# A hybrid attention and RWKV-7 block on eight cores: queries, gates and two output products in pairs of whole panels, turned once after their gated sum, and the mix product ahead of the memory keys

### What does this kernel compute?

```python
hn = rms_norm(h, norm_mix)
q, k, v, p_rwkv, gates = split(hn @ w_in)          # 1024, 256, 256, 3*1024+448, 2*2048
o_att  = window_sink_attention(rope(norm(q)), rope(norm(k)), v, sinks) @ w_att_o
o_rwkv = rwkv7_time_mix(p_rwkv, ...) @ w_rwkv_o    # r, k, v, decay, a, gate lora (g2)
g_att, g_rwkv = split(sigmoid(gates))
h = h + (g_att * o_att + g_rwkv * o_rwkv) @ w_mix_out
h = h + cross_attention(rms_norm(h), rms_norm(mem))   # xq, xk, xv, xo
h = h + swiglu(rms_norm(h))                           # ffn, out
```

### What was edited?

Queries, gates, `att_o` and `rwkv_o` are no longer computed with even and odd k in the two halves of a bank. Two panels of different features are used together, each half of the bank taking all k of its own 512 features, and the loads come in that order (`panel_at`). The sigmoid and the gated sum are done by tokens, and one turn of the sum (two banks, four transposes each) stands ahead of `mix`. The queries keep one turn of a whole bank. The receptance is treated likewise, and the gate's second low-rank product (`g2`) moves its weights and is turned, in place of 16 products with stationary weights. `mix` is followed by the four `xk` panels instead of being interleaved with them. VectorE's sum of the memory's squares is put behind the gated sum. The arithmetic and the bytes loaded are otherwise the same. The diff, cut to its core:

```diff
--- before
+++ after
...
 
 ORDER = (["lw", "la"] + ["k"] * 4 + ["w2a2"] + ["k"] * 4 + ["v"] * 8 + ["ak"] * 2 + ["av"] * 2
          + ["aq"] * 8 + ["xg"] * 2 + ["r"] * 8 + ["g2"] + ["gates"] * 32 + ["att_o"] * 8 + ["rwkv_o"] * 8
-         + (["mix"] * 4 + ["xk"]) * 4 + ["xv"] + ["xq"] * 4 + ["xv"] * 3 + ["xo"] * 4 + ["ffn"] * (2 * KF))
+         + ["mix"] * 16 + ["xk"] * XH + ["xv"] + ["xq"] * 4 + ["xv"] * 3 + ["xo"] * 4 + ["ffn"] * (2 * KF))
...
+RT = CH + 2
+PAIRED = ("aq", "gates", "att_o", "rwkv_o")
+COPIED = {"aq": 1, "xg": 2, "r": 2, "gl": 1} | {_m: NARROW[_m][0] for _m in ("mix", "xq", "xo", "ffn", "out")}
 CHUNK0 = {}
 _n = 0
-for _name, (_c, _k) in NARROW.items():
+for _name, _c in COPIED.items():
     CHUNK0[_name] = _n
     _n += _c
+def panel_at(i):
+    name = ORDER[i] if i < SHARED else "out"
+    if name not in PAIRED:
+        return i
+    rows = NARROW[name][1] // KW
+    c, n = divmod(AT_PANEL[name].index(i), 2 * rows)
+    return AT_PANEL[name][(2 * c + n % 2) * rows + n // 2]
...
+FILL_EVENTS = [(4, "xg_raw", 0), (4, "xg_raw", 1), (7, "xg", 0), (19, "xg_act", 0),
+               (28, "r_raw", 0), (28, "r_raw", 1), (30, "r", 0), (30, "r", 1), (30, "gl_raw", 0), (30 + KW, "gl", 0)]
+FILL_EVENTS += [(30 + KD * (_c + 1), "gates", _c) for _c in range(4)]
...
 
     n = FILLED[step]
-    return AT_PANEL["xg"][0] + (n // 2 if n <= 4 else 2 + (n - 4) // 3 if n < 28 else 10 + n // 32 + max(n - 32, 0) // 2)
+    if n <= 28:
+        return AT_PANEL["xg"][0] + min(n, 4) // 2 + max(n - 4, 0) // 6 * 2
+    return AT_PANEL["g2"][0] + n // 30 + max(n - 30, 0) // 4 * 2
...
+            def flat_turn(b, tokens_of, j):
+                at = b.rearrange("p (h f t) -> p f h t", h=2, t=CH)[:, j, :, :]
+                return tr(at, tokens_of[:, j * P:(j + 1) * P], ident)
+            def turn_whole(name, c):
+                n = CHUNK0[name] + c
+                b = use(f"{name}{c}")
+                pe.wait_ge(s["raw_out"], n + 1)
+                for j in range(NC // P):
+                    last = flat_turn(b[:, :], by_tokens[:, n % 2, :], j)
+                last.then_inc(s["turned"], 1)
...
+            def narrow_pairs(name, tokens, turn_before=None):
+                chunks, kd = NARROW[name]
+                for c in range(chunks // 2):
+                    b = use(f"{name}_raw{c}")
+                    for k in range(kd):
+                        if k % KW == 0:
+                            w = (take(), take())
+                        for n, q in enumerate(halves):
+                            last = mm(b[q, :], tokens(k), w[n][:, k % KW * NC:(k % KW + 1) * NC], start=k == 0,
+                                      stop=k == kd - 1)
+                            if k % KW == KW - 1:
+                                last.then_inc(s["panel_used"], 1)
+                        if k == KW - 1 and turn_before and not c:
+                            turn_whole(*turn_before)
+                        yield
+            def narrow(name, tokens, ready=None, turn_last=True):
...
-            all_of(narrow("aq", mine, turn_last=False))
-            def turn_shifted(dst, name, own):
-
-
-                b = use(dst)
-                n = CHUNK0[name] + own
-                width = 2 * P if name == "xg" else NC
+            all_of(narrow_pairs("aq", mine))
+            def turn_gate_input():
+                b = use("xg")
+                n = CHUNK0["xg"]
                 pe.wait_ge(s["raw_out"], n + 1)
-                for i in range(width // CH):
+                for i in range(2 * P // CH):
                     last = mm(b[halves[i % 2], i // 2 * (CH + 1) + 1:(i // 2 + 1) * (CH + 1)],
                               by_tokens[:, n % 2, i * CH:(i + 1) * CH], stack, start=True, stop=True)
                 last.then_inc(s["turned"], 1)
                 pe.wait_ge(s["raw_out"], n + 2)
-                pe.wait_ge(s["last_rows"], 1)
-                for i in range(width // P):
+                pe.wait_ge(s["last_rows"], 3)
+                for i in range(2):
                     last = mm(b[:, i * (CH + 1):i * (CH + 1) + 1], by_tokens[:, (n + 1) % 2, i * P:(i + 1) * P],
-                              last_rows[:, :], start=True, stop=True)
+                              last_rows[:, 2:3], start=True, stop=True)
+                last.then_inc(s["turned"], 1)
+            def turn_receptance():
+                n = CHUNK0["r"]
+                two = [split(use(f"r{m}")[:, 0:4 * RT], 4) for m in range(2)]
+                pair = lambda j: two[j // 2][:, j % 2 * 2:j % 2 * 2 + 2, :]
+                pe.wait_ge(s["raw_out"], n + 1)
+                for j in range(4):
+                    last = tr(pair(j)[:, :, 2:RT], by_tokens[:, n % 2, j * P:(j + 1) * P], ident)
+                last.then_inc(s["turned"], 1)
+                pe.wait_ge(s["raw_out"], n + 2)
+                for j in range(4):
+                    last = mm(pair(j)[:, :, 1], by_tokens[:, (n + 1) % 2, j * P:(j + 1) * P], last_rows[:, 0:2], start=True,
+                              stop=True)
                 last.then_inc(s["turned"], 1)
 
...
             def receptance():
 
-                for c in range(2):
-                    b = use(f"r_raw{2 * c}")
-                    for k in range(KD):
-                        if k % KW == 0:
-                            take()
-                        w = four_wide(at.n - 1)
-                        mm(b[halves[k % 2], :], mine(k), w[:, k % KW, :, :], start=k < 2, stop=k >= KD - 2)
-                        if k % 2:
-                            yield
-                        if k == KW - 1:
-                            b_ahead = use(f"r_raw{2 * c + 1}")
-                        if k % KW == KW - 1:
-                            for n in range(k - 3, k + 1):
-                                last = mm(b_ahead[quads[n % 4], :], ahead(n), w[:, n % KW, :, :], start=n < 4,
-                                          stop=n >= KD - 4)
-                            last.then_inc(s["panel_used"], 1)
-                            if k == KW - 1:
-                                if c:
-                                    turn_shifted("r0", "r", 0)
-                                else:
-                                    turn_shifted("xg", "xg", 0)
-                            yield
+                b = use("r_raw0")
+                for k in range(KD):
+                    if k % KW == 0:
+                        take()
+                        take()
+                        w = [four_wide(at.n - 2 + n) for n in range(2)]
+                    for n, q in enumerate(halves):
+                        mm(b[q, :], mine(k), w[n][:, k % KW, :, :], start=k == 0, stop=k == KD - 1)
+                    yield
+                    if k % 2:
+                        if k == 1:
+                            b_ahead = use("r_raw1")
+                        for n in range(4):
+                            m = k - 1 + n % 2
+                            last = mm(b_ahead[quads[n], :], ahead(m), w[n // 2][:, m % KW, :, :], start=k == 1,
+                                      stop=k == KD - 1)
+                            if k % KW == KW - 1 and n >= 2:
+                                last.then_inc(s["panel_used"], 1)
+                        if k == 1:
+                            turn_gate_input()
+                        yield
 
             def gate_lora():
 
                 w = take()
                 pe.wait_ge(s["xg_act"], 1)
-                b = use("g2")
-                for p in range(PAIRS):
-                    for k in range(2):
-                        last = mm(at64(b, p), w[:, k * RW + p * P:k * RW + (p + 1) * P], lg[:, k, 1:CH + 1], start=k == 0,
+                b = use("gl_raw0")
+                for k in range(2):
+                    for n, q in enumerate(halves):
+                        last = mm(b[q, :], lg[:, k, 1:CH + 1], w[:, k * RW + n * NC:k * RW + (n + 1) * NC], start=k == 0,
                                   stop=k == 1)
-                    if p == PAIRS - 1:
+                    if k:
                         last.then_inc(s["panel_used"], 1)
-                    if p == 3:
-                        turn_shifted("r1", "r", 2)
-                    if p % 2:
-                        yield
-
-            fillers = [gate_lora_in(), receptance(), gate_lora(), narrow("gates", mine),
-                       narrow("att_o", lambda k: oT[:, k, :], turn_last=False)]
+                        turn_receptance()
+                    yield
+            fillers = [gate_lora_in(), receptance(), gate_lora(), narrow_pairs("gates", mine, turn_before=("gl", 0)),
+                       narrow_pairs("att_o", lambda k: oT[:, k, :])]
 
...
             for rest in fillers:
                 all_of(rest)
             pe.wait_ge(s["y_final"], 1)
-            all_of(narrow("rwkv_o", lambda k: yq[:, k, :], turn_before=("att_o", 3), turn_last=False))
```

(161 more changed lines are left out.)

### What does the profiler show before the change?

How to read it: one execution, slowest core, us unless ns; L and a number is a source line. 1 busy time by engine, 2 the same in 40 slices (tenths; PEclk the granted TensorE clock), 3 DMA queues, 4 the chain that set the end, 5 groups by cost and what they waited for, 6 DMA issues and landing times.

```text
span 844.3 us, 14354 instructions; the slowest of 8 cores (820.5 to 844.3 us)
## 1 busy us (share of the span) xinstructions
PE 730.1 (86%) x6394; PEld 413.7 (49%) x6394; DVE 236.7 (28%) x360; ACT 177.2 (21%) x294; POOL 48.9 (6%) x46
## 2 busy tenths in 40 slices
PE   4999999999999999999999999998666576666665
PEld 3877879455665566555456677443122122221111
DVE  2849856774322222113440142200000000000000
ACT  4474844022412111011200111211000000000000
POOL 0445321000000000000000000000000000000000
PEclk9999999999988888888999999999999999999999
DMA  8975446998598977897999999999999999999995
GB/s 273 331 226 188 167 156 234 285 322 264 186 293 260 328 276 251 270 305 250 328 343 345 341 331 341 336 341 333 343 341 342 334 341 340 340 341 338 342 339 201
DMA packets 44396, 250.00 MB, mean 296 GB/s; under 512 B 3952, under 2 KB 4080, under 8 KB 17840
## 3 DMA queue, kind: packets, MB, share of 16 engines
q1 hardware_dynamic: 43744, 246.14, 87.0%
q0 software_dynamic: 448, 2.88, 1.2%
q10 hardware_dynamic: 144, 0.08, 0.0%
HBM read 248.83 MB, written 0.26 MB: 295 GB/s over the span
## 4 chain that ended last, share of the span: by engine, by line
PE 59%; DMA 33%; DVE 5%; ACT 1%; issue 1%; SPq 0%; ACTq 0%; DVEq 0%
PE st L491 22%; DMA ring<-in_panels 11%; PE mb L520 7%; PE st L463 6%; DMA MTT<-in_panels 4%; DMA vT<-in_panels 4%; DMA ring<-in_out_panels 4%; DMA hn<-in_panels 4%; DMA gates<-in_out_panels 4%; PE st L894 3%; PE st L549 2%; PE st L551 2%; PE st L550 2%; PE st L647 2%; PE st L474 2%; DMA hn<-in_x 2%
## 5 line engine op out<-in xcount | busy, mean ns | idle before, releaser
L491 PE MATMUL st<-ring,vecs 128*64 128x512 f32 x360 | 84.7, 600 | 27.0 <-DMA ring<-in_panels 26.5
L491 PE MATMUL st<-ring,hn 128*64 128x512 f32 x272 | 73.2, 674 | 0.0
L1664 DVE TENSOR_TENSOR chain<-st,vecs 128x256 f32<-128x256 f32 x11 | 4.7, 425 | 230.1 <-ACT vecs L1279 230.1
L491 PEld LDWEIGHTS st<-ring,vecs 128*64 128x64 f32 x360 | 24.4, 137 | 77.6 <-issue 47.4
L969 ACT ACTIVATE by_tokens<-st 128x512 f32<-128x512 f32 (+1 forms) x34 | 19.8, 583 | 177.0 <-PE st L491 173.5
L969 ACT ACTIVATE by_tokens<-st,rs 128x512 f32<-128x512 f32 x23 | 15.8, 687 | 193.3 <-PE st L491 193.3
L463 PE MATMUL st<-hn,ring 128*128 128x256 f32 (+1 forms) x256 | 44.8, 335 | 12.6 <-DMA ring<-in_panels 11.0
L549 PE MATMUL st<-whi,xhi 128*128 128x512 f32 x128 | 51.2, 400 | 2.4 <-DVE wlo L1333 1.8
L551 PE MATMUL st<-wlo,xhi 128*128 128x512 f32 x128 | 49.9, 390 | 0.0
L550 PE MATMUL st<-whi,xlo 128*128 128x512 f32 x128 | 49.9, 390 | 0.0
L474 PEld LDWEIGHTS st<-cst,by_tokens 128*64 128x64 f32 x816 | 34.8, 143 | 30.1 <-issue 26.6
(11 more groups left out here) (342 smaller groups left out, 997.1 us busy)
## 6 DMA issues: line engine op xcount, KB each, us to landing
ring<-in_panels SPq DMA_DIRECT2D x138, 1024.0 KB, 15.9
vecs<-in_panels SPq DMA_DIRECT2D x23, 1024.0 KB, 22.4
MTT<-in_panels SPq DMA_DIRECT2D x14, 1024.0 KB, 31.8
kT<-in_panels SPq DMA_DIRECT2D x10, 1024.0 KB, 21.0
vT<-in_panels SPq DMA_DIRECT2D x10, 1024.0 KB, 19.3
hn<-in_panels SPq DMA_DIRECT2D x10, 1024.0 KB, 33.7
ring<-in_out_panels SPq DMA_DIRECT2D x8, 1024.0 KB, 33.7
gates<-in_panels SPq DMA_DIRECT2D x5, 1024.0 KB, 32.2
```

What stands on the lines that cost most here:

```text
L491: last = mm(b[halves[k % 2], :], tokens(k), w[:, k % KW * NC:(k % KW + 1) * NC], start=k < 2, stop=k >= kd - 2)
```

### How fast was the old version?

| | |
|---|---|
| median of three runs | 844.93 us |
| profiled execution, slowest core | 846.46 us |
| its span (core 3) | 844.3 us |
| medians of the dies: cores 0 to 3, cores 4 to 7 | 843.3 us at clock 0.962; 822.8 us at clock 0.995 |
| TensorE matmul, VectorE, ScalarE busy | 730.1, 236.7, 177.2 us |
| DMA | 250.00 MB, mean 296 GB/s |

### What was predicted before the run?

TensorE was taken to bound the kernel from 200 to 400 us, with saturated loads behind; 8.0 us saved less about 2.2 us of added waiting gave a net 5.8 us, so 839.0 us, range 833.0 to 844.0.

### What happened to the run time?

Change in run time: -1.1%.

The changed kernel takes 834.80 us (median of four runs, 834.04 to 835.49), beside 844.94 us (844.06 to 845.98) for the kernel before. The ratio is 0.9885, with a 95% interval of 0.9861 to 0.9909: 10.1 us less.

What follows compares the result with a forecast made beforehand.

Steps and rivals of the forecast that it cites:

- TensorE bounds the part up to 400 us and its saved time moves the loads forward: 200 to 400 us: TensorE busy 196.53 of 200 us, DMA at 0.80; time saved there moves the saturated rest forward.
- 8.0 us less work: TensorE before about 400 us: turns, low-rank gate product and smaller terms together save 8.0 us.
- the split: Gate and attention output turns 5.7 us, low-rank gate product 1.8, receptance and query turns 1.5 saved; low-rank gate turn 1.0 more.
- 2.2 us more waiting at the end of the chain, net 5.8 us: RWKV chain's end: two fewer fill steps leave TensorE waiting about 2.2 us longer for VectorE; net gain 5.8 us.
- The saving carries over to the end one for one: TensorE time saved before about 400 us moves the whole saturated rest forward, so the net 5.8 us reaches the end.
- priced most turns at the slow clock: Before 400 us: eight gate turns at 0.54 us (reduced clock), three attention output turns at 0.47 us (full clock).
- The order of mix and keys costs and gains nothing: Behind 400 us: mix ahead of keys uses panels faster than they load, 1.94 us a panel, but this is not paid.
- The loads stay saturated behind 400 us: 400 to 557 us: DMA at 1.00 and 337 GB/s stays saturated, so changes there cost or give almost nothing.
- The wait for the gated sum: Behind 400 us: the gated sum must be turned before the mix product, some 3 us of waiting, not paid.
- A pair needs two panels at once; were TensorE to starve at each, the kernel would end at 850 us: Strongest opposing way: about 0.8 us starved at some 16 pairs, 13 us lost against 8 saved; chance of slower 0.07.

### Why was the prediction right in its mechanism and too small in its size?

The main cause of the 10.1 us is that TensorE has less to do up to the start of the RWKV output product. Read on one core whose granted clock was 1.00 up to there in both kernels, its busy time from the query product on fell from 222.41 to 214.47 us, and the output product starts at 371.3 in place of 378.7 us. TensorE hands panel slots back, so the weight loads run earlier: such cores loaded 298 GB/s on average from 149 to 370 us before and 307 after.

Runs bear this out when cores of like clock are compared. Some cores have a slow stretch, about 160 us in which the granted clock is 0.81, and others keep the full clock. With the pairs, and the order of mix and memory keys as before, full-clock cores took 821.2 us against 829.2 for the kernel before. With twelve turns' worth of matmuls put back they took 828.3 us, though the added lumps also made TensorE wait. With seven eighths of twelve turns' matmuls cut from the kernel before, on another chip, cores with a slow stretch took 835.1 in place of 839.8 us and full-clock cores 817.1 in place of 820.1. So the turns' matmuls are shown to carry 45% of the 10.4 us that the change gives cores with a slow stretch. How the rest divides between other TensorE work and the fewer copies and handovers is not shown.

- **TensorE bounds the part up to 400 us and its saved time moves the loads forward.** Right. The slowest core loaded 313 GB/s from 200 to 400 us, up from 266; a part of that rise is its clock, 0.97 in place of 0.85 in this stretch. At clock 1.00 in both kernels the rise is from 298 to 307 GB/s.
- **8.0 us less work.** Right: 7.9 us measured at full clock. Within it the split was only estimated. The low-rank gate product measured 1.87 us, a panel's time, in place of 3.7.
- **2.2 us more waiting at the end of the chain, net 5.8 us.** This term was mis-sized. The wait for the RWKV output rose by 1.5 us (0.6 to 2.1), and other waits shrank by about 1.0, so about 0.5 us was lost in all, and the net was 7.4 us. (5.8 us off 844.93 is 839.1, which the forecast gave as 839.0.)
- **The saving carries over to the end one for one.** Not shown, and too low for the slowest cores, which all have a slow stretch: there the gain is 10.4 us (829.4 against 839.8 us), 3.0 us above the 7.4 at the output product. At full clock the two ends were read on different chips, 7.4 us at the output product on one and 8.0 us at the end on the other. On that other chip the output product started some 11 us sooner on full-clock cores (371.4 and 373.4 us with the pairs, 382.7 to 386.1 with only the order changed), so the end did not keep all of it. The forecast priced most turns at the slow clock but let everything else count at the same price on every core. That the slow clock makes saved work worth more is argued and not shown: cutting the turns gave 4.7 us with a slow stretch and 3.0 without, but pairs against the kernel with only its order changed gave 8.5 and 8.3.
- **The order of mix and keys costs and gains nothing.** Right. The order changed alone gave 829.5 against 829.2 us at full clock, and undone in the changed kernel 829.9 against 829.4 us with a slow stretch.
- **The loads stay saturated behind 400 us.** This step failed, though the gain was larger than forecast all the same. On the slowest core the DMA share fell to 0.85 at 450 to 480 us and to 0.61 at 480 to 520 us, since TensorE ran the memory's keys and values at clock 0.81. The loads wait for slots once TensorE is behind. In the paired kernel with the order as before, cores at about full clock held 336 GB/s from 450 to 520 us, and one at 0.81 loaded 268. The forecast had read the stretch behind 400 us at clock 1.00 and had no term for a lower clock there. So the slowest core's output product began 27.4 us sooner (373.65 in place of 401.04), of which its end kept 10.9 us. The wait for the gated sum, forecast at about 3 us, was 1.1 us.
- **A pair needs two panels at once; were TensorE to starve at each, the kernel would end at 850 us.** It did not come: in the stretch read at clock 1.00 no wait for a panel's load is among the changed kernel's waits. On the other chip such waits came to 0.4 and 0.8 us on two cores of the paired kernel.

That the slow stretch moved, from inside the RWKV chain to behind it, is not the main gain. Cores with no slow stretch in either kernel gain 8 us. In one execution of the paired kernel two cores with the stretch from about 275 to 435 us ended at 835.0 and 832.3 us, and four with it behind the chain at 836.2 to 838.5 us. Two cores of the kernel before with only its order changed, the stretch from about 310 to 470 us, ended at 843.7 and 842.0 us. A slow stretch costs 14 to 20 us: 17.4 and 19.7 before (846.6 against 829.2 and 839.8 against 820.1), 14.3 with the order alone changed (843.8 against 829.5) and 14.1 with pairs (835.3 against 821.2). Whether it costs less after the change, and so holds a part of the 10.4 us, the runs don't settle.

Two effects of the clock remain open. Why it fell at 230 us or not at all before, and at about 380 us on every core after, is not known: no run moved it at will. And on the chip where the kernel before rarely had the stretch (2 of 56 core spans), the pairs had it on 15 of 32, so that the slowest core took 839.9 us with them and 836.3 us before (medians). The order changed alone had it on 6 of 32. Whether the pairs bring the stretch on was not tested, but the gain of 10.1 us in the slowest core's time is shown only on a chip where the kernel before had the stretch already.

### What carries over to other kernels?

Where weights stream through a ring, read in which stretch TensorE gives slots back too late, and take work out ahead of that point; work that only regroups a result (here a turn per chunk) can be a place to look, as it may be done once, after the elementwise steps. Count bytes loaded by a fixed time, on cores of like clock: it shows at once what a change gained early and gave back late. And compare cores of like clock before believing a median, as here three kernels with medians from 836 to 847 us had full-clock cores within 1.2 us of each other.

### What did the runs show of the hardware?

The granted clock of the slow stretch is 0.81 of 2.4 GHz, between the levels of 1.2 and 2.4 GHz, and it stood for about 160 us (230 to 393 us on core 3 before, 380 to 542 us on core 5 after). It ended once as TensorE idled in the chain's tail and once in the midst of full work. The Trainium skill, "TensorE: Matmul & The Clock Gate", Part 1, tells of a peak-current limiter that takes a whole die to 13/16 of the clock under the load of several of its cores, and holds it while the load lasts. The level agrees, since 13/16 is 0.8125. Two things differ here: in one execution of the paired kernel the cores went by pairs (2 and 3 fell inside the chain, 0 and 1 behind it, on one die; 4 and 5 fell behind it, 6 and 7 not at all, on the other), and on core 5 the clock came back with TensorE busy 5.00 of 5.00 us around that time, as these windows of the changed kernel show:

```profile
535.00:540.00 5.00, 5.00 (x30) 1.70 (x26) 3.54 (x7) 2.02 (x3) 0.00 (x0) 0.81 0.99 356
540.00:545.00 5.00, 5.00 (x36) 1.91 (x34) 0.52 (x1) 0.69 (x1) 0.00 (x0) 0.84 0.99 328
545.00:550.00 5.00, 5.00 (x26) 1.65 (x24) 0.00 (x0) 1.17 (x2) 0.00 (x0) 1.00 1.01 338
```

How often the stretch comes differs by chip too: the kernel before had it on 2 of 52 counted core spans of one chip and on 80 of 94 of the other.

At the end of the chain, where TensorE waits for VectorE, the clock also fell for some 5 to 10 us, on two cores to 0.50, the level of 1.2 GHz, in five-microsecond windows. After the change four cores of the profiled execution had such a fall, and on the slowest the output product's first sixteen instructions took 5.71 us in place of the 3.65 us of a core that stayed at 1.00.
